# A two-layer hybrid attention and gMLP trunk: own orders of issue for steps 1, 2 and 8, some early loads in another order, and the output weights stored in two contiguous halves

## The diff under test

`first` gets a new order on all engines and other banks; `second(1)` and `eighth(8)` take the place of `step(1)` and `step(8)`, with their own order on TensorE, ScalarE and VectorE; `step` loses its branches for those two. The arithmetic is the same, and every call in the new orders stood in the old. GpSimd issues the load of section u ahead of the two loads of unit 3's x. SyncE's queue holds its early loads (the gate bias of both layers and the x of unit 4) until u has landed, where it was gg before. `w_out` is laid out on the host as two halves of 512 columns, each contiguous for a partition (16 KB of fp32 in HBM, 8 KB of bf16 in SBUF), where each half was 8 rows of 2 KB, 1 KB in SBUF.

```diff
@@ layouts and loads
-    w_out = dram("w_out", [DEPTH, 128, 8, D], F32, IN)
+    w_out = dram("w_out", [DEPTH, 2, 128, 8, 512], F32, IN)
-    Wout = sb("Wout", [128, 8, D], BF16)
+    Wout = sb("Wout", [128, 2, 8, 512], BF16)
-                m = nc.tensor.matmul(o[:], lhsT=y, rhs=Wout[:, c, hf * 512:(hf + 1) * 512],
+                m = nc.tensor.matmul(o[:], lhsT=y, rhs=Wout[:, hf, c, :],
-                c = slice(h * 512, (h + 1) * 512)
-                nc.gpsimd.dma_start(out=Wout[:, :, c], in_=w_out[l][:, :, c]).then_inc(d_wo[h], 16)
+                nc.gpsimd.dma_start(out=Wout[:, h], in_=w_out[l, h]).then_inc(d_wo[h], 16)
         load_sec(0, "vg")
-        load_x(units[3])
         nc.gpsimd.dma_start(out=WsT[:, 0], in_=wsT_d[0]).then_inc(d_wst[0], 16)
         load_sec(0, "u")
+        load_x(units[3])
-        sy.wait_ge(d_w["gg"], 16)
+        sy.wait_ge(d_w["u"], 16)
@@ TensorE, first (old, then new)
-            project(a, "ga", 0, 0, s_ga, s_sg)
-            project(a, "ga", 1, 2, s_ga, s_sg)
-            project(a, "gg", 0, 1, s_gg, s_sgg)
-            project(a, "gg", 1, 7, s_gg, s_sgg)
-            for r in range(3):
-                score(a, 0, 0, r)
+            project(a, "ga", 0, bD, s_ga, s_sg)
+            score(a, 0, 0, 0)
+            score(a, 0, 0, 1)
+            project(a, "ga", 1, bA, s_ga, s_sg)
+            project(a, "gg", 0, bC, s_gg, s_sgg)
+            score(a, 0, 0, 2)
+            score(a, 0, 1, 0)
+            score(a, 0, 1, 1)
+            project(a, "gg", 1, bB, s_gg, s_sgg)
+            score(a, 0, 1, 2)
+            score(a, 1, 0, 0)
+            weigh(a, 0, 0)
+            score(a, 1, 0, 1)
+            vgm(a, 0, bD)
+            score(a, 1, 0, 2)
+            weigh(a, 0, 1)
+            vgm(a, 1, bA)
+            score(a, 1, 1, 0)
+            project(a, "u", 0, bC, s_u, s_ug)
+            project(a, "u", 1, bB, s_u, s_ug)
+            gmlp(a, 0, bD)
+            score(a, 1, 1, 1)
+            score(a, 1, 1, 2)
+            weigh(a, 1, 0)
+            gmlp(a, 1, bA)
+            weigh(a, 1, 1)
+            turn(n, 0, bC)
+            turn(n, 1, bB)
+        def second(g):
+            prev, a, b = at_step(g)
+            turns, kvs = turn_at(g), kv_at(g)
+            score(a, 0, 0, 0)
+            score(a, 0, 0, 1)
+            project(a, "ga", 0, bD, s_ga, s_sg)
+            project(a, "ga", 1, bA, s_ga, s_sg)
+            score(a, 0, 0, 2)
+            score(a, 0, 1, 0)
+            project(a, "u", 0, bC, s_u, s_ug)
+            project(a, "gg", 0, bD, s_gg, s_sgg)
+            project(a, "gg", 1, bB, s_gg, s_sgg)
+            gate0(0, bA)
+            project(a, "u", 1, bD, s_u, s_ug)
+            score(a, 0, 1, 1)
+            vgm(a, 0, bA)
+            weigh(a, 0, 0)
+            score(a, 0, 1, 2)
+            k_proj(kvs[0], bC)
+            gate0(1, bB)
+            k_norm(kvs[0], bC)
+            out(prev, 0, 0, bD)
+            score(a, 1, 0, 0)
+            v_proj(kvs[0], bB)
+            weigh(a, 0, 1)
+            score(a, 1, 0, 1)
+            project(b, "q", 0, bA, s_q, s_qn)
+            out(prev, 0, 1, bB)
+            q_norm(b, 0, bC)
+            out(prev, 1, 0, bD)
+            out(prev, 1, 1, bC)
+            score(a, 1, 0, 2)
+            gmlp(a, 0, bB)
+            score(a, 1, 1, 0)
+            vgm(a, 1, bD)
+            score(a, 1, 1, 1)
+            score(a, 1, 1, 2)
+            turn(turns[-1], 0, bC)
+            project(b, "q", 1, bA, s_q, s_qn)
+            out(a, 0, 0, bB)
+            weigh(a, 1, 0)
+            q_norm(b, 1, bC)
+            weigh(a, 1, 1)
+            out(a, 0, 1, bD)
+            turn(turns[-1], 1, bC)
+            gmlp(a, 1, bB)
+        def eighth(g):
+            prev, a, b = at_step(g)
+            turns, kvs = turn_at(g), kv_at(g)
+            score(a, 0, 0, 0)
+            score(a, 0, 0, 1)
+            project(a, "gg", 0, bA, s_gg, s_sgg)
+            score(a, 0, 0, 2)
+            project(a, "ga", 0, bB, s_ga, s_sg)
+            project(a, "u", 0, bC, s_u, s_ug)
+            project(a, "ga", 1, bD, s_ga, s_sg)
+            project(a, "gg", 1, bA, s_gg, s_sgg)
+            out(prev, 1, 0, bB)
+            turn(turns[0], 0, bC)
+            k_proj(kvs[0], bA)
             score(a, 0, 1, 0)
             weigh(a, 0, 0)
             score(a, 0, 1, 1)
+            k_norm(kvs[0], bA)
+            turn(turns[0], 1, bD)
             score(a, 0, 1, 2)
-            vgm(a, 0, 0)
+            out(prev, 1, 1, bB)
+            score(a, 1, 0, 0)
+            vgm(a, 0, bC)
+            k_proj(kvs[1], bD)
+            project(b, "q", 0, bA, s_q, s_qn)
+            project(a, "u", 1, bB, s_u, s_ug)
+            k_norm(kvs[1], bD)
+            v_proj(kvs[0], bC)
+            q_norm(b, 0, bB)
             weigh(a, 0, 1)
-            vgm(a, 1, 7)
-            for r in range(3):
-                score(a, 1, 0, r)
-            gmlp(a, 0, 0)
+            score(a, 1, 0, 1)
+            v_proj(kvs[1], bD)
+            gmlp(a, 0, bB)
+            vgm(a, 1, bC)
+            score(a, 1, 0, 2)
+            project(b, "q", 1, bA, s_q, s_qn)
             score(a, 1, 1, 0)
-            project(a, "u", 0, 1, s_u, s_ug)
+            turn(turns[-1], 0, bD)
+            score(a, 1, 1, 1)
             weigh(a, 1, 0)
-            score(a, 1, 1, 1)
-            project(a, "u", 1, 2, s_u, s_ug)
-            gmlp(a, 1, 7)
+            out(a, 0, 0, bB)
             score(a, 1, 1, 2)
-            turn(n, 0, 1)
-            turn(n, 1, 2)
+            q_norm(b, 1, bD)
+            out(a, 0, 1, bC)
+            turn(turns[-1], 1, bD)
+            gmlp(a, 1, bB)
             weigh(a, 1, 1)
@@ step, TensorE: the branches that go
-            if g == 1:
-                gate0(0, bB)
-            else:
-                out(prev, 1, 0, bB)
+            out(prev, 1, 0, bB)
             k_proj(kvs[0], bC)
             ada1(g, 0, bA)
             weigh(a, 0, 0)
-            if g == 8:
-                turn(turns[0], 0, bA)
-                turn(turns[0], 1, bD)
-            else:
-                vgm(a, 0, bD)
+            vgm(a, 0, bD)
             score(a, 0, 1, 1)
             k_norm(kvs[0], bC)
             score(a, 0, 1, 2)
-            if g == 1:
-                gate0(1, bA)
-                out(prev, 0, 0, bB)
-            else:
-                out(prev, 1, 1, bA)
-            if g == 8:
-                vgm(a, 0, bD)
-            if b and g != 1:
+            out(prev, 1, 1, bA)
+            if b:
                 project(b, "q", 0, bB, s_q, s_qn)
             score(a, 1, 0, 0)
             weigh(a, 0, 1)
             v_proj(kvs[0], bC)
-            if g == 1:
-                out(prev, 0, 1, bA)
-                out(prev, 1, 0, bB)
-            if g == 8:
-                k_proj(kvs[1], bA)
             project(a, "u", 1, bD, s_u, s_ug)
-            if g == 1:
-                out(prev, 1, 1, bA)
-                project(b, "q", 0, bB, s_q, s_qn)
-            if g == 8:
-                v_proj(kvs[1], bC)
-                k_norm(kvs[1], bA)
             gmlp(a, 0, bA)
@@ ScalarE, first
-            gate_attn(a, 0, 0)
-            gate_attn(a, 1, 2)
-            gate_gmlp(a, 0, 1)
-            gate_gmlp(a, 1, 7)
-            for kv in range(2):
-                for r in range(3):
-                    prob(a, 0, kv, r)
-            v_square(a, 0, 0)
-            invert(a, 0)
-            v_scale(a, 0)
-            v_square(a, 1, 7)
+            prob(a, 0, 0, 0)
+            prob(a, 0, 0, 1)
+            prob(a, 0, 0, 2)
+            prob(a, 0, 1, 0)
+            prob(a, 0, 1, 1)
+            gate_attn(a, 0, bD)
+            gate_attn(a, 1, bA)
+            gate_gmlp(a, 0, bC)
+            gate_gmlp(a, 1, bB)
+            prob(a, 0, 1, 2)
             prob(a, 1, 0, 0)
             prob(a, 1, 0, 1)
+            v_square(a, 0, bD)
+            prob(a, 1, 0, 2)
+            v_square(a, 1, bA)
+            v_scale(a, 0)
             v_scale(a, 1)
-            prob(a, 1, 0, 2)
+            invert(a, 0)
             prob(a, 1, 1, 0)
             square(3)
             scale(3)
+            prob(a, 1, 1, 1)
+            prob(a, 1, 1, 2)
@@ ScalarE, eighth, its first half
+        def eighth(g):
+            prev, a, b = at_step(g)
+            kvs, norms = kv_at(g), norm_at(g)
+            square(norms[0])
+            prob(a, 0, 0, 0)
+            scale(norms[0])
+            prob(a, 0, 0, 1)
+            invert(prev, 1)
+            gate_gmlp(a, 0, bA)
+            gate_attn(a, 0, bB)
+            gate_gmlp(a, 1, bA)
+            gate_attn(a, 1, bD)
+            prob(a, 0, 0, 2)
+            k_square(kvs[0], bA)
+            prob(a, 0, 1, 0)
+            prob(a, 0, 1, 1)
+            k_scale(kvs[0], bA)
+            square(13)
+            v_square(a, 0, bC)
+            prob(a, 0, 1, 2)
+            scale(13)
+            k_square(kvs[1], bD)
+            v_scale(a, 0)
+            q_square(b, 0, bA)
...
```

(188 more changed lines are left out.)

## The program it belongs to

```
ada = silu(c) @ w_ada[l] + b_ada[l]; shift, scale, gate = split(ada)
h = rms(x) * norm_gain * (1 + scale) + shift
q | k | v | g_attn | u | v_gmlp | g_gmlp = h @ w_in[l]        # 1024 -> 2816
A = windowed attention (+-128 tokens, 8 heads, 2 KV heads, QK-norm, ALiBi, sink) * silu(g_attn)
M = u * (w_s @ rms(v_gmlp) + b_s) per 128-token chunk * silu(g_gmlp)
x = x + gate * (concat[A, M] @ w_out[l])
```

## Baseline

| | |
|---|---|
| median of 3 runs | 694.01 us |
| profiled execution, its own time | 691.66 us |
| span of its slowest core (core 6) | 690.6 us |
| spans of the 8 cores | 684.2 to 690.6 us |
| TensorE matmul busy | 612.0 us, 89% of the span |
| VectorE, ScalarE, GpSimd busy | 64%, 58%, 19% |
| projection matmuls (line 402, 128x256), 1920 of them | 224.0 us busy |
| chain that ended last, TensorE's share | 81% |

### One profiled run, no edit

How to read it: one execution, slowest core, us unless ns; L and a number is a source line. 1 busy time by engine, 2 the same in 40 slices (tenths; PEclk the granted TensorE clock), 3 DMA queues, 4 the chain that set the end, 5 groups by cost and what they waited for, 6 DMA issues and landing times.

```text
span 690.6 us, 14548 instructions; the slowest of 8 cores (684.2 to 690.6 us)
## 1 busy us (share of the span) xinstructions
PE 612.0 (89%) x4977; PEld 441.5 (64%) x5045; DVE 439.8 (64%) x769; ACT 399.2 (58%) x760; POOL 132.4 (19%) x162
## 2 busy tenths in 40 slices
PE   0169499999999999999997899799999999999994
PEld 0157276577767776767675576567676767676751
DVE  0284355757767675858686577558586867676664
ACT  2126735565757565756674475557575757575650
POOL 7033001203030212020212213020202020202010
PEclk9999889999999999999999899999999999999997
DMA  8999996655546262212217729220202020100001
GB/s 137 207 204 180 238 159 91 150 126 130 116 116 131 93 122 62 93 62 92 83 43 122 170 75 171 75 88 37 92 33 92 32 93 32 63 32 31 32 32 61
DMA packets 20515, 68.99 MB, mean 100 GB/s; under 512 B 2004, under 2 KB 6228, under 8 KB 19036
## 3 DMA queue, kind: packets, MB, share of 16 engines
q0 software_dynamic: 9920, 30.94, 27.5%
q1 hardware_dynamic: 10524, 37.13, 15.5%
HBM read 79.07 MB, written 17.83 MB: 140 GB/s over the span
## 4 chain that ended last, share of the span: by engine, by line
PE 81%; DMA 8%; ACT 3%; issue 3%; DVE 2%; POOL 1%; another core or an unknown queue 1%; ACTq 0%; DVEq 0%; POOLq 0%
PE ps L402 34%; PE ps L481 16%; PE ps L413 8%; PE ps L448 6%; DMA sb_WA<-w_q 6%; PE ps L464 6%; DMA sb_Wout<-w_out 3%; PE ps L371 2%; PE ps L357 2%; PE ps L425 2%; PE ps L388 2%; PE ps L433 1%; PE ps L422 1%; ACT sb_PT L713 1%
## 5 line engine op out<-in xcount | busy, mean ns | idle before, releaser
L402 PE MATMUL ps<-sb_hT,sb_WA 128*128 128x256 bf16 x1920 | 224.0, 275 | 8.1 <-DMA sb_WA<-w_u 5.4
L402 PEld LDWEIGHTS ps<-sb_hT,sb_WA 128*128 128x128 bf16 x1920 | 188.5, 99 | 35.2 <-issue 9.2
L713 ACT ACTIVATE sb_PT<-ps 128x512 bf16<-128x512 f32 x204 | 114.2, 586 | 17.3 <-PE ps L448 16.8
L1184 POOL COPY sb_Kz<-sb_Kn 64x1536 bf16<-64x1536 bf16 (+1 forms) x40 | 56.4, 1409 | 208.4 <-DVE sb_Kn L869 205.8
L1196 POOL TENSOR_TENSOR sb_rden<-sb_rden,sb_sg 128x512 f32<-128x512 f32 x34 | 39.3, 1155 | 255.0 <-ACT sb_rden L722 255.0
L448 PE MATMUL ps<-sb_Qz,sb_Kz 128*128 128x256 bf16 x408 | 72.1, 275 | 7.5 <-ACT sb_PT L713 7.3
L481 PE MATMUL ps<-sb_Wout,sb_yTa 128*128 128x512 bf16 x239 | 66.5, 389 | 12.0 <-DVE sb_yTa L948 4.9
L481 PE MATMUL ps<-sb_Wout,sb_yTm 128*128 128x512 bf16 x271 | 71.1, 385 | 0.1
L887 DVE TENSOR_TENSOR sb_ug<-ps,sb_sgg 128x512 bf16<-128x512 f32 x34 | 23.5, 692 | 65.7 <-PE ps L402 65.7
L413 PE MATMUL ps<-sb_WA,sb_hT 128*128 128x512 bf16 x262 | 64.5, 382 | 0.6
L960 DVE TENSOR_TENSOR ps<-ps,sb_gate_bc 128x512 f32<-128x512 f32 x68 | 47.2, 694 | 23.4 <-PE ps L481 23.3
(11 more groups left out here) (114 smaller groups left out, 757.3 us busy)
## 6 DMA issues: line engine op xcount, KB each, us to landing
x<-sb_xres SPq DMA_DIRECT2D x18, 512.0 KB, 3.2
sb_xres<-x SPq DMA_DIRECT2D x17, 512.0 KB, 4.2
out<-sb_xres SPq DMA_DIRECT2D x16, 512.0 KB, 2.8
sb_xres<-xin SPq DMA_DIRECT2D x14, 512.0 KB, 5.2
sb_WB<-ada POOLq DMA_DIRECT2D x12, 512.0 KB, 10.9
sb_Wout<-w_out POOLq DMA_DIRECT2D x4, 1024.0 KB, 42.5
sb_Wout<-ada POOLq DMA_DIRECT2D x4, 512.0 KB, 25.2
sb_spare<-ada POOLq DMA_DIRECT2D x4, 512.0 KB, 15.6
```

What stands on the lines that cost most here:

```text
L402: m = nc.tensor.matmul(pj[:, jj * 256:(jj + 1) * 256], lhsT=W[:, kc, c0:c0 + 128], rhs=H[:, kc, :], start=(kc == 0), stop=(kc == 7))
L713: nc.scalar.activation(out=PT[kv * 3 + r][:], in_=ps[3 + t % 2][:], func=AF.Exp).then_inc(s_pt, 1)
L1184: nc.gpsimd.tensor_copy(out=Kz[kv][half, :, c:c + n.w], in_=bass.AP(tensor=v.tensor, offset=v.offset, ap=[list(v.ap[0]), [0, 6], list(v.ap ...
```

## Timing with the edit

Change in run time: -1.1%.

| | before | changed |
|---|---|---|
| median of 4 runs, us | 694.07 (693.91 to 695.11) | 685.97 (683.78 to 689.84) |
| ratio, 95% interval | | 0.9886 (0.9841 to 0.9932) |
| profiled execution, own time | 691.66 | 683.78 |
| span of its slowest core (core 6 in both) | 690.6 | 682.7 |
| TensorE matmul busy | 612.0 | 613.1 |

The kernel is faster by 8.1 us (1.1%), where 17 were forecast. Some executions of these kernels ran with one die at a lower clock and took several per cent longer; all medians and ranges here leave them out. The two profiles of core 6 say where the gain comes from. Every step begins with a run of score matmuls, so the starts of those runs are the boundaries of the steps. First the timeline of TensorE in the kernel before (start, time taken, engine, line, operation): the starts of steps 1, 2, 8, 9 and 10.

The account below looks back on a forecast made before the run. TensorE was taken to bound the kernel, 612.0 of 690.6 us busy, so time could come only from its standstills. The terms summed as 694 - 6.5 + 0.5 - 6 - 5 = 677 us, with a range of 670 to 685 us.

Parts of the forecast that it names:

- full DMA stretch: From 60 to 100 us the DMA engines are full, so the same bytes only change places and unit 3's x lands late.
- one wait in the second step: In the second step, 0.5 us was counted as lost to a wait.
- The term for `first`: In `first`, idle time and slow projections made 11.8 us together, of which 6.5 us would be won.
- The term for the eighth step: In the eighth step, waits for a bank and keys plus a low clock cost 8.3 us; 6 would be won.
- a reserve for new waits: In the eighth step, the new order was to keep 6 us of the 8.3 us found there.
- The term for Wout: In step 9, contiguous 8 KB rows would land Wout's second half in 13 us, enough to win 5 us.
- The rival in the forecast: Late x and gate weights cost `first` and second step over 12 us, eighth step trades waits; about 697 us, slower 0.03.

## Afterwards

### Why the prediction was right in direction and wrong in size

**The main cause.** In the changed kernel TensorE stands still for 10.2 us of the second step, from 107.8 to 118.0 us. ScalarE waits there 7.1 and 4.3 us for the two blocks of unit 4's x, whose squares the new order puts ahead of the exponentials that TensorE needs. With the squares and scale (and VectorE's normed rows) later in that step, and nothing else touched, the kernel took 671.7 us instead of 686.0. That is 14.3 us for a place in an order; on core 6 the second step gave 10.0 of them and the steps from 2 to 7 another 2.9, where smaller waits for ScalarE went too. With the order as changed, but SyncE's queue released by the load of section gg, as before, instead of the load of u, the kernel took 674.4 us.

**Where the forecast failed.** It said that the full DMA stretch would make unit 3's x late, and allowed 0.5 us for one wait in the second step; that step became 10.3 us longer. It priced the wrong x. The change holds SyncE's queue until section u has landed, and that keeps back unit 4's x, which goes out at 79 us instead of 64. In the second step its squares moved from behind the sixth exponential to behind the third (in a part of ScalarE's program that the diff above leaves out). Both could be read before the result; the times could be read only roughly. With the 17 to 27 us that this load needed before, an issue at 79 us would give a landing at 96 to 107 us, and ScalarE came to the squares at 102 us: this estimate, which takes 79 and 102 from the changed kernel's trace, leaves a wait of up to 5 us, half of what was measured.

**How the terms add up.** Against the forecast of 677 us the second step came 9.8 us dearer, `first` 2.2 us, and steps 2 to 7 and the rest, which were put at nothing, 1.6 us; the eighth step and step 9 came 4.4 us cheaper. That makes the 9 us between 677 and 686.

**What could not be read from the rows of before.** The load took not 27 but 35 us. During its second half GpSimd's queue carried Wout in the new contiguous layout. From 96 to 101 us the two queues moved 70 and 69 packets, of 8 KB and, on average, of 3.2 KB. With the old layout of Wout, in packets of 1 KB, SyncE's queue moved 0.77 MB in the same five microseconds instead of 0.22, x landed up to 9 us sooner, and the wait of 10.2 us was gone with all orders as changed. A kernel in which only layer 0's Wout was read in small packets took 677.5 us. So the hold, the packets and the place in ScalarE's order each had to be there; taking away any one removed the wait, in three different kernels. The Trainium skill, in "DMA: Bandwidth & Descriptors", section "Queues, rings and completion order", says that a DMA engine goes round robin between its queues and switches at packet boundaries. By that rule the larger packet gets the larger share of bytes, and the traces agree as far as the profile's packets are the ones meant: 70 against 69 with the contiguous Wout, and 143 against 143 with small packets, from 96 to 99 us.

**The term for `first`: -6.5 us forecast, -4.3 measured.** The mechanism was right for the load of section u and not for the exponentials. Section u landed at 78 us (issued at 11.9, 66.1 on the way) instead of 87.7, and its wait of 5.4 us went. The forecast also said that scores spread among projections hide their exponentials. They did not: a wait of 3.3 us for one stayed, with 3.6 instead of 1.9 us for the product behind it at half clock, and 2.1 us for a bank that VectorE frees came new. The trace has ScalarE busy ahead of that exponential: from 69.0 to 73.7 us it goes through four gates and two table loads of 1.28 us, one before the gates and one behind them. Unit 3's x itself did no harm; ScalarE took its squares at 85.8 us without waiting.

**The term for the eighth step: -6 us forecast, -9.5 measured.** The waits for a bank and for keys went and the clock stayed full. With the old order put back in that step alone the kernel took 696.1 us, 10.1 more than the changed one. The forecast kept a reserve for new waits that did not come.

**The term for Wout: -5 us forecast, -5.9 measured in step 9,** with the loads landing in 9.3 and 11.0 us instead of 12.3 and 17.5. This was right for the late load. The forecast left out that the early load of the same tensor shares the DMA engines with others. Put back as a whole, the old layout made the kernel no slower (684.2 against 686.0 us): its wait of 6.5 us in step 9 with half clock behind it came back, and the one of 10.2 us in the second step went. With the squares of unit 4's x moved out of the way, the same edit cost 9.9 us (681.6 against 671.7). The layout's worth is only seen when the other wait is gone.

**The rival in the forecast** (x and gate weights so late in the full DMA stretch that `first` and the second step lose over 12 us, 697 us) had the right kind of event, but not which x nor that it acts through ScalarE's order. Full DMA engines alone did not forbid the gain: the three kernels without the wait of 10.2 us that kept the new order of step 8 and layer 1's Wout contiguous took 672 to 678 us.

### What to carry to other kernels

When a change holds a queue back, list every load behind the hold, and for each find who wants it first in the new order; an engine that runs in order stops on a late tile with everything behind it, however ready that is. Put work on data that come late and are needed late (here the squares of the next rows) behind the work that the bottleneck engine waits for. In this kernel a layout with larger packets sped its own load up and slowed another queue's down while both ran, so price such a layout for each place where it is loaded, and don't judge it by putting it back in a kernel where a second wait can hide its worth.

### What the runs showed of the hardware

In these traces two DMA queues with work share the engines packet for packet and not byte for byte. On core 6 GpSimd's and SyncE's queues moved 70 and 69 packets from 96 to 101 us, 94 and 93 in the next five microseconds and 97 and 97 in the five after that, with GpSimd's contiguous loads; with Wout in packets of 1 KB it was 143 and 143 from 96 to 99 us; and in the kernel before 169 and 164 from 75 to 80 us. SyncE's queue got 0.22 MB in five microseconds against packets of 8 KB, and 0.77 and 0.85 MB against packets of mostly 1 KB. Together the two queues moved 0.78 MB in that stretch with the large packets and 1.10 and 1.14 MB with the small ones, as the profile counts them (for the converting load, the bf16 bytes written). A byte of SyncE's plain copy took less of the engines' time than a written byte of the converting load: with the old layout of both layers, 0.77 MB took 53.3% of it and 0.33 MB 49.9%. In step 9 the converting load was faster in large packets: on core 6 a half of Wout landed in 9.3 and 11.0 us, against 12.3 and 17.5 us in small ones.
